# Table loads of ScalarE by hand replaced by one-column Ln activations in a two-block transformer kernel

## The edit

`table()` no longer loads the set by hand. It runs an Ln on one column of a constant, so that the set loaded is the one that comes by itself for Ln. The other load by hand, ahead of the first `ln_c`, goes. Calls of `table()` move: the two in the first block's decay and gate code go; in `boundary` one stands before the last square of a first half, one after `root(0)`, one before the Ln of the next norm; one in the last boundary before its last square of the first half and one after `roots(0)`; one after the MLP.

```diff
         def table():
-            e.preload_act_table_set("natural_log_exp_and_others")
+            q.wait_ge(*at(("eps",)))
+            e.activation(SC[:, 63:64], EPSC[:, 0:1], ACT.Ln)
...
-            if n != "attn":
-                table()
             if nx is None:
                 for p in range(4):
+                    if p == 3:
+                        table()
                     squares(0, p)
                     gained(0, 2 * p)
                     gained(0, 2 * p + 1)
...
                         roots(0)
                     gained(1, 2 * p)
                     gained(1, 2 * p + 1)
+                    if p == 0:
+                        table()
...
             squares(0, 2)
+            table()
             squares(0, 3)
             for p in range(2):
                 split(b, p)
             root(0)
+            table()
             squares(1, 0)
...
             if nx != "mlp":
+                table()
                 q.wait_ge(*at(("sum", nx)))
...
         table()
-        q.wait_ge(*at(("eps",)))
         q.wait_ge(*at(("sum", "mix")))
...
-        e.preload_act_table_set("natural_log")
         for p in range(2):
             q.wait_ge(*at(("exp_c", p)))
...
                 e.activation(TB, TB, ACT.Ln).then_inc(*up("a_mix", ("lg", p)))
-                if p:
-                    table()
...
-            if tag == "bg" and m:
-                table()
-            if tag == "av":
+            elif tag == "av":
...
         stage("mlp", (U["w1", 0], U["w1", 1]), mlp_in, mlp_out)
+        table()
         i = U["k", 0]
```

More of the change, by code:

```diff
@@ L217 @@
     reciprocal = memset = reduce_max = reduce_sum = tensor_tensor_scan = copy_predicated = bn_stats = bn_aggr = any
-    affine_select = dma_start = then_inc = wait_ge = preload_act_table_set = any
+    affine_select = dma_start = then_inc = wait_ge = any
 K8 = list(range(8))
```

## The computation

```python
def rms_norm(x, g):
    xf = x.astype(jnp.float32)
    y = xf * lax.rsqrt(jnp.mean(xf * xf, axis=-1, keepdims=True) + EPS)
    return (y * g.astype(jnp.float32)).astype(x.dtype)
...
        h = rms_norm_2(x, norm_mix_pre[i])
        ...
        x = x + rms_norm_2(h, norm_mix_post[i])
        x = x + rms_norm_2(conv_gated_ffn(rms_norm_2(x, norm_ffn_pre[i]), ...), norm_ffn_post[i])
```

## The kernel as it stood

| | |
|---|---|
| time, median of 3 runs | 2244.26 us (2244.09 to 2249.99) |
| profiled execution | 2244.09 us, span 2242.3 us |
| PE busy | 2199.1 us (98%) |
| DVE busy | 1114.1 us (50%) |
| ACT busy | 883.2 us (39%) |
| POOL busy | 1074.7 us (48%) |
| chain that ended last | PE 86%, DVE 8%, ACT 2%, POOL 1%, issue 1%, DMA 1% |

### Profiler output for the unedited kernel

How to read it: one execution, slowest core, us unless ns; L and a number is a source line. 1 busy time by engine, 2 the same in 40 slices (tenths; PEclk the granted TensorE clock), 3 DMA queues, 4 the chain that set the end, 5 groups by cost and what they waited for, 6 DMA issues and landing times.

```text
span 2242.3 us, 28761 instructions
## 1 busy us (share of the span) xinstructions
PE 2199.1 (98%) x11650; PEld 1827.0 (81%) x11650; DVE 1114.1 (50%) x1726; ACT 883.2 (39%) x1666; POOL 1074.7 (48%) x815
## 2 busy tenths in 40 slices
PE   7999999999999999999999999999999999999998
PEld 4888676778888888888888888888888889888887
DVE  4786877545512213386771535521634447625253
ACT  4653544454423324475532223443322335322234
POOL 2665445355354445534444444444443454554444
PEclk9999999999999999999999999999999999999999
DMA  7222343473222222312223232232222222222221
GB/s 288 76 76 95 113 159 124 160 275 128 76 99 107 91 99 94 116 39 77 75 94 113 80 108 94 94 113 95 87 84 94 87 92 85 94 94 87 104 106 62
DMA packets 41253, 237.29 MB, mean 106 GB/s; under 512 B 4640, under 2 KB 6816, under 8 KB 15776
## 3 DMA queue, kind: packets, MB, share of 16 engines
q1 hardware_dynamic: 39328, 231.23, 28.9%
q10 hardware_dynamic: 1792, 4.22, 0.6%
HBM read 225.99 MB, written 8.39 MB: 105 GB/s over the span
## 4 chain that ended last, share of the span: by engine, by line
PE 86%; DVE 8%; ACT 2%; POOL 1%; issue 1%; DMA 1%; DVEq 0%; SPq 0%; POOLq 0%; ACTq 0%
PE PS L732 85%; DVE DD L1868 1%; POOL WL L2607 1%; DVE HLO L1874 1%; PE PS L1162 1%; DVE PS L1874 1%; DVE X L1868 1%; DVE SCT L2189 1%; DVE SQ L1874 1%; DVE VV L1871 0%; DMA X<-in_xt 0%; ACT SB L1630 0%; ACT WH L1313 0%; DVE SB L2235 0%; DVE SB L1874 0%
## 5 line engine op out<-in xcount | busy, mean ns | idle before, releaser
L2607 POOL TENSOR_TENSOR WL<-RAW,WH 128x512 fp32r<-128x512 f32 (+1 forms) x688 | 917.9, 1363 | 1033.0 <-ACT WH L1313 1021.7
L732 PE MATMUL PS<-HHI,WH 128*128 128x512 f32 x1488 | 595.3, 400 | 0.2 <-DVE GB L1874 0.2
L732 PE MATMUL PS<-HHI,WL 128*128 128x512 f32 x1488 | 581.2, 391 | 0.0
L732 PE MATMUL PS<-HLO,WH 128*128 128x512 f32 x1488 | 581.1, 391 | 0.0
L1313 ACT ACTIVATE WH<-RAW 128x512 fp32r<-128x512 f32 (+1 forms) x688 | 378.4, 613 | 413.0 <-PE PS L732 391.3
L732 PEld LDWEIGHTS PS<-HHI,WH 128*128 128x128 f32 x1488 | 280.3, 188 | 72.5 <-issue 10.5
L732 PEld LDWEIGHTS PS<-HHI,WL 128*128 128x128 f32 x1488 | 280.2, 188 | 59.4
L732 PEld LDWEIGHTS PS<-HLO,WH 128*128 128x128 f32 x1488 | 280.5, 189 | 57.1 <-issue 2.4
L732 PE MATMUL PS<-UF,WH 128*128 128x512 f32 (+1 forms) x832 | 223.9, 357 | 0.0
L1868 DVE TENSOR_TENSOR T<-PS,R 128x512 f32<-128x512 f32 x112 | 76.9, 690 | 214.3 <-PE PS L732 208.9
L732 PEld LDWEIGHTS PS<-UF,WH 128*128 128x128 f32 x832 | 148.4, 189 | 22.7
(11 more groups left out here) (350 smaller groups left out, 3307.4 us busy)
## 6 DMA issues: line engine op xcount, KB each, us to landing
RAW<-in_wts SPq DMA_DIRECT2D x190, 1024.0 KB, 4.8
FW<-in_wts SPq DMA_DIRECT2D x6, 1024.0 KB, 17.3
spill<-T SPq DMA_DIRECT2D x24, 256.0 KB, 4.1
RAW<-in_wts SPq DMA_DIRECT2D x8, 768.0 KB, 4.1
GT<-spill SPq DMA_DIRECT2D x20, 256.0 KB, 4.7
X<-in_xt SPq DMA_DIRECT2D x2, 1024.0 KB, 9.1
out_x<-X SPq DMA_DIRECT2D x8, 256.0 KB, 2.4
X<-in_xt SPq DMA_DIRECT2D x2, 768.0 KB, 8.5
```

The costliest lines, as they stand in the source:

```text
L732: return e.matmul(o_, l, r, start=start, stop=stop)
L2607: return e.tensor_tensor(o_, a, b, f)
```

## On the chip

Slower: a run takes 0.88% more time than it did.

The changed kernel takes 2265.94 us (2261.18 to 2271.24) against 2245.8 us (2244.09 to 2249.99) of the kernel before in runs taken beside it: a ratio of 1.0088, 95% interval 1.0069 to 1.0106. It is slower, by 15 to 24 us. The profiled execution took 2267.57 us with a span of 2265.8 us; its mean granted clock of TensorE was 0.991, against 0.997 in the profiled execution of before.

A forecast was written before the change was run, and what follows sets the result against it. TensorE bounds the kernel (98% busy), with ScalarE's Ln and Exp in the chain at the norms. Boundaries and end 5.1, branch norms 3.8 + 2.0, together 10.9 us on 2244.3: 2255, with new waits 2256 us; range 2249.5 to 2263.

## Afterwards

### Why the forecast of a slower kernel was right and its size too small

The main cause of the outcome is the loss of the set that holds Ln and Exp together. Table loads on ScalarE rise from 24 to 65, and those between Ln and Exp lie in the chain that TensorE waits for. By the starts of the same matmuls they delay TensorE by 9.9 us at the branch norms and by 5.4 us at the boundaries and the end, of 19.7 us between the means of the two kernels. The other 4.4 us are not located; the runs of the changed kernel have a lower granted clock of TensorE (0.9918 in the mean against 0.9952).

- The change would put a load of 1.28 us between every Ln and Exp, and one ahead of Ln where `table()` does not prepare it. Right: in the trace after, 1103.31 and 2257.06 are such loads, and each of the eight branch norms has two. The Trainium skill, page "ScalarE: Activation LUTs", section "Rules for kernel authors", says to use the set with both functions where exp and ln go together, for one load and not two; the trace agrees, 24 loads against 65. Its section "What ACT_TABLE_LOAD costs" gives 1283 ns for the load, as here, and a drain of 1380 ns on top, which this trace does not show: the activation behind the load that starts at 352.10 us starts at 353.39 us.
- Three boundaries and the end would pay one load each, 5.1 us. Right as a sum: changed alone they took 1.0025 of the time before (1.0012 to 1.0038), about 5.6 us, and by the starts of the same matmuls 5.4 us. Single boundaries were off: two paid 1.9 us, one 0.2 us, and the end 1.4 us, so that the sum came out partly by luck.
- Three branch norms on the chain would pay 5.8 us, one load each before Exp and what the idle time of ScalarE left of the load before Ln. Right, norm by norm: behind them the same matmuls of TensorE came 1.4, 2.0 and 2.7 us later, together 6.0 us, in two executions of the changed kernel and in one with the branch norms alone changed.
- The step that failed first is that the other five branch norms are off the chain and cost nothing, with less than 1 us in the sum for new waits. They came onto it. In the trace of the changed kernel the chain also passes three norms that stood in the kernel before at 402.14, 435.39 and 455.49 us, and over the last two the lag of TensorE grew by 3.8 to 3.9 us in all three executions without the common set. Among its waits there was a new one of 1.9 us, at 461 us. Giving the last five norms the common set again, by one load in idle time, took this growth down to 0.3 us and the kernel from 2268.01 to 2256.94 us.
- The second step that failed is that TensorE's clock was left as it was, without a term of its own. The mean granted clock was 0.9918 over 12 runs of the changed kernel against 0.9952 over 30 of before, and with the branch norms alone changed it was 0.9917 and the kernel 14.6 us slower (10 to 19), more than the 9.9 us at its norms. What a lower clock cost in the end is the 4.4 us that the loads leave over, as far as is known; where it cost them stays open.
- The start would cost nothing. Right: changed alone it took 1.0004 of the time (0.9989 to 1.0018).
- The range rested on a time before that was itself low. The profiled execution of before, with a clock of 0.997, took 2244.09 us; over 30 later runs that kernel took 2242.4 to 2255.84 us at clocks of 0.991 to 0.998, 2247.2 us in the mean. The same waits in the same stretch, 2.48 us at the longest between 60 and 165 us, left the clock at 1.00 in one execution and at 0.92 in another. The Trainium skill, page "TensorE: Matmul & The Clock Gate", section "Part 1: The HAM clock gate", says of the slow phase at a kernel's start that it varies from run to run, one kernel giving different counts of slow matmuls. The spread here lies in mid kernel: between 60 and 165 us the changed kernel had a clock of 0.92 in one profiled execution and 0.98 in another.

With the five norms counted at what they cost, the forecast's sum would have been 14.7 us, close to the 15.3 us that the matmuls show at the loads; the price of a load on the chain was right, and the list of the norms on the chain too short.

What stays open is the source of the other 4.4 us. That the clock is lower in the changed kernel is firm (all 12 runs at 0.994 or below, against 11 of 30 before). That longer waits bring some of it is likely: between 190 and 490 us TensorE was 20.5 us at the lower clock in each of three executions with all branch norms changed, against 10.2 to 13.7 us in three with them as before. But the stretch grew by only 0.6 us beyond the norms' own delay, less than the 2 to 3 us by which executions with the same norms differ. The lower clock that did cost time in the traces lay ahead of the first branch norm, up to 6 us, and it came up in the changed kernel, with the start alone and with the branch norms alone, but not with the boundaries alone. Whether the change makes it more frequent or the runs drew it by chance is not shown: the single runs have only a mean clock.

### What to carry to other kernels

Two functions that alternate on ScalarE should share a table set, loaded by hand if the one that comes by itself for the first lacks the second; a one-column activation ahead prepares only its own function. Work that the chain of the trace before does not pass is not free for that: before it is put at nothing, compare what it will grow by with the slack that it has. Here two such norms, each with two loads of 1.28 us more, brought 3.8 us. To see what a change adds at one place, follow the starts of the same matmuls through both traces; the length of a wait can stay as it was while its end moves. Before a few us are read from two traces, look at the granted clock of several runs: here runs of one kernel lay up to 13 us apart, at clocks of 0.991 to 0.998.

### What the runs showed of the hardware

A wait of TensorE is answered by the clock in some executions and not in others. With the same waits between 60 and 165 us the window's granted clock was 1.00 with the boundaries alone changed and 0.92 with the branch norms alone changed, though the two programs do the same up to about 146 us, and the clock had fallen in the second before that:

```profile
60.00:165.00 105.00, 99.28 (x763) 85.96 (x763) 86.42 (x87) 63.74 (x95) 70.33 (x43) 1.00 0.23 80
```

```profile
60.00:165.00 105.00, 99.31 (x701) 85.83 (x701) 80.83 (x79) 60.12 (x88) 67.49 (x41) 0.92 0.20 69
```

TensorE counts as busy for 99.3 us in both, but 763 matmuls fall into the one and 701 into the other: the busy share does not show the loss, the clock column does.

Time at the lower clock is not lost time by itself. Each of three executions with all branch norms changed had 20.5 us at the lower clock between 190 and 490 us, 7 to 10 us more than three with the norms as before, and yet the same matmuls took only 0.6 us more there than the norms' own 9.9 us, where 7 to 10 us at half the clock would be 3 to 5 (an estimate).
